# Six places instead of four for the experts' weight panels, and the context rows loaded later

### Which function is being tuned?

```python
def clamped_swiglu(hgu):
    gate, up = jnp.split(hgu, 2, axis=-1)
    gate = jnp.minimum(gate, SWIGLU_LIMIT)
    up = jnp.clip(up, -SWIGLU_LIMIT, SWIGLU_LIMIT)
    return gate * jax.nn.sigmoid(SWIGLU_ALPHA * gate) * (up + 1)

def first_block(x, c, ...):
    mod = silu(c) @ w_ada + b_ada                  # six rows: shift, scale, gate, twice
    x = x + gate1 * hybrid_mixer(modulate(x, norm1_w, shift1, scale1), ...)
    h = modulate(x, norm2_w, shift2, scale2)
    # routed_moe: for each token the four best experts by h @ w_router + b_router,
    # y = sum over them of gate_e * (clamped_swiglu(h @ w1[e] + b1[e]) @ w2[e] + b2[e])
    x = x + gate2 * routed_moe(h, ...)
    return rms_norm(x, final_norm_w)

def reference(x, c, ..., ctx_2, ...):
    x = first_block(x, c, ...)
    return second_block(x, c_2, ctx_2, ...)        # retention, MLP, neighbourhood attention, MLP
```

### What does the change do?

The panels get six places in a new order. The halves of `ring`, first and second before, are now second and fourth; `hid` stays third and `hT` becomes sixth. The first is put together of the second half of `yacc` and a block over `diag` and `gtmp`; the fifth of a block over `gateb[1]` and `lnrow[0]` and one over the tail of the constants, widened by 768 words, where the constants that are not used after the mixer now stand. For this the two gate rows change places, the final norm's row goes to `lnrow[1]`, and the output biases b2 are loaded into `tok[2]`; the context's rows therefore can't be loaded before the output biases have been used, in the first pair of experts, and they are now issued by GpSimd at that point.

```diff
-        return self.slots[slot][:, 4 * h:4 * h + 4, :]
+        return self.slots[slot][h]
...
-        slots = [ring[:, 0], ring[:, 1]]
-        wide = slots + [hid, hT]
+        wide = [halves(yacc[:, 2:4, :].rearrange("p a b -> p (a b)"), diag_gtmp[:, :]), halves(ring[:, 0]), halves(hid),
+                halves(ring[:, 1]), halves(gate_row, cst[:, tail:tail + 2048]), halves(hT)]
...
-        E = expert_sems("e_", 4)
+        E = expert_sems("e_", len(wide))
...
-        b2sb = gtmp.rearrange("p a b -> p (a b)")
+        b2sb = tok[:, 2, :]
...
-                if n == 24:
-                    rows_of("ctx_2", 2, ctx_in)
                 first_unit(n, words)
 
             loads = Count()
             pe_ = a["panels_e"]
-            sp.wait_ge(unit_used, len(order) - 2)
-            panel(pe_[0], loads, start=True)
-            sp.wait_ge(unit_used, len(order))
-            panel(pe_[1], loads, start=True)
-            for j in range(2, 4):
-                sp.wait_ge(tiles_free, j - 1)
-                panel(pe_[j], loads, start=True)
-            with turns(sp, pe_.shape[0] // 4 - 1, {loads: 4}) as i:
-                for j in range(4):
-                    panel(at(pe_, i * 4 + (4 + j)), loads)
+            for used, value in ((b2_go, 1), (unit_used, len(order) - 2), (tiles_free, 1), (unit_used, len(order)),
+                                (rows_ready, XT), (tiles_free, 2)):
+                sp.wait_ge(used, value)
+                panel(pe_[loads.n], loads, start=True)
+            with turns(sp, pe_.shape[0] // 6 - 1, {loads: 6}) as i:
+                for j in range(6):
+                    panel(at(pe_, i * 6 + (6 + j)), loads)
...
+            pool.wait_ge(b2_used, 1)
+            pool.dma_start(tok[:, 2:4, :], a["ctx_2"][0].rearrange("(t p) n -> p t n", p=P)).then_inc(ctx_in, 16)
...
                     if e == 1:
+                        if start:
+                            EM.settle()
+                            dve.memset(idle[:, 1:2], 0.0).then_inc(b2_used, 1)
                         places(indices, offsets)
```

More of the change, by code:

```diff
@@ L244 @@
 CONSTS, CONST_COLS = {}, 0
-for _name, _shape in (("ident", (P,)), ("upper", (P,)), ("strict", (P,)), ("lvl", (LEVELS, P)),
-                      ("lcount", (3 * P,)), ("swap", (P,)), ("dist", (2, SEQ)),
+for _name, _shape in (("ident", (P,)), ("upper", (P,)), ("strict", (P,)), ("swap", (P,)), ("dist", (2, SEQ)),
                       ("rope", (2, 2, SEQ)), ("iota", (P,)), ("tab_e", (3 * EXPERTS,)), ("tab_s", (3 * EXPERTS,)),
-                      ("tab_j", (1,))):
+                      ("tab_j", (1,)), ("lvl", (LEVELS, P)), ("lcount", (3 * P,))):
     CONSTS[_name] = (CONST_COLS, _shape)
@@ L302, in program @@
         xn = sb("xn", XT, D)
+        with ExitStack() as stages:
+            rows4 = stages.enter_context(nc.sbuf_tensor("rows4", [P, 4 * D], F32))
+        gate_row = rows4[:, D:3 * D]
         gateb = sb("gateb", 2, D)
         lnrow = sb("lnrow", 2, D)
-        cst = sb("cst", CONST_COLS)
+        tail = CONST_COLS - (LEVELS + 3) * P
+        cst = sb("cst", tail + 2048)
         def const(name):
@@ L329, in program @@
         scol = sb("scol", 4, KT)
+        with ExitStack() as stages:
+            diag_gtmp = stages.enter_context(nc.sbuf_tensor("diag_gtmp", [P, 2048], F32))
         diag = sb("diag", KT, P)
+        gtmp = sb("gtmp", 2, 512)
         stats = sb("stats", 4, 2, 6)
@@ L344, in program @@
         idle = sb("idle", 4)
-        gtmp = sb("gtmp", 2, 512)
         more_i = sb("more_i", 1, dt=I32)
@@ L389, in program, with halves @@
         units = ring.rearrange("p s k (h n) -> p (s k h n)", h=2).rearrange("p (u k n) -> p u k n", u=4, k=KT)
-        slots = [ring[:, 0], ring[:, 1]]
-        wide = slots + [hid, hT]
+        def halves(*parts):
+            if len(parts) == 1:
+                return [parts[0][:, 0:4, :], parts[0][:, 4:8, :]]
+            return [v.rearrange("p (k n) -> p k n", k=4) for v in parts]
+        wide = [halves(yacc[:, 2:4, :].rearrange("p a b -> p (a b)"), diag_gtmp[:, :]), halves(ring[:, 0]), halves(hid),
+                halves(ring[:, 1]), halves(gate_row, cst[:, tail:tail + 2048]), halves(hT)]
         def carve(start, *shape):
@@ L502, in program @@
         b1_go = sem("b1_go")
+        b2_used = sem("b2_used")
         b1_in = sem("b1_in")
@@ L640, in panel @@
             def panel(src, panels, start=False):
-                slot = panels.n % len(wide)
                 for h, used in enumerate((E["half0"], E["done"])):
@@ L645, in panel, with half_panel @@
                         sp.wait_ge(used, panels.at(1 - len(wide)))
-                    dst = wide[slot][:, 4 * h:4 * h + 4, :]
-                    sp.dma_start(dst, src[:, h * UNIT:(h + 1) * UNIT].rearrange("p (k n) -> p k n", k=4))\
-                        .then_inc(E["landed"][slot][h], 16)
+                    half_panel(src, panels.n % len(wide), h)
                 panels.n += 1
+            def half_panel(src, slot, h):
+                sp.dma_start(wide[slot][h], src[:, h * UNIT:(h + 1) * UNIT].rearrange("p (k n) -> p k n", k=4))\
+                    .then_inc(E["landed"][slot][h], 16)
             def rows_of(name, row0, arrived):
@@ L757, in _ @@
             pool.wait_ge(unit_used, 7)
-            pool.dma_start(cst[:, P:], a["consts"][:, P:]).then_inc(consts_in, 16)
+            pool.dma_start(cst[:, P:CONST_COLS], a["consts"][:, P:]).then_inc(consts_in, 16)
             pool.dma_start(smallw[:, :], a["smallw"]).then_inc(small_in, 16)
@@ L767, in _ @@
             pool.dma_start(b2sb[0:EXPERTS, :], a["b2"][0]).then_inc(b2_in, 16)
-            pool.dma_start(lnrow[:, 0, :], param_row(a["final_norm_w"], D)).then_inc(rows_in, 16)
+            pool.dma_start(lnrow[:, 1, :], param_row(a["final_norm_w"], D)).then_inc(rows_in, 16)
             pool.wait_ge(b1_go, 1)
@@ L2352, in _ @@
                 if i == 2:
-                    spread_gates(0, 2, (0,))
+                    step(copy(gmul[:, 0, :], mod(0, 2, 0)))
+                    spread_gate(gmul[:, 0, :], 1)
                 if i == 3:
                     step(copy(gmul[:, 0, :], mod(0, 5, 0)))
-                    spread_gate(gmul[:, 0, :], 1)
+                    spread_gate(gmul[:, 0, :], 0)
             S.settle()
@@ L2442, in gated_rows @@
                     dve.wait_ge(rows_full, c + 1)
-                step(tt(xn[:, t, cols], bank[4 + 2 * c + t][:, :], gateb[:, 0, cols], ALU.mult))
+                step(tt(xn[:, t, cols], bank[4 + 2 * c + t][:, :], gateb[:, 1, cols], ALU.mult))
                 step(tt(tok[:, t, cols], tok[:, t, cols], xn[:, t, cols], ALU.add))
@@ L2686, in _ @@
             for t in range(XT):
-                m = tt(yacc[:, t, :], yacc[:, t, :], gateb[:, 1, :], ALU.mult)
+                m = tt(yacc[:, t, :], yacc[:, t, :], gateb[:, 0, :], ALU.mult)
             step(m)
@@ L2720, in grown_rows @@
                     elif t < XT:
-                        m = stt(tok[:, t, :], tok[:, t, :], ALPHA, lnrow[:, 0, :], ALU.mult, ALU.mult)
+                        m = stt(tok[:, t, :], tok[:, t, :], ALPHA, lnrow[:, 1, :], ALU.mult, ALU.mult)
                     else:
```

### What does the profiler show before the change?

How to read it: one execution, slowest core, us unless ns; L and a number is a source line. 1 busy time by engine, 2 the same in 40 slices (tenths; PEclk the granted TensorE clock), 3 DMA queues, 4 the chain that set the end, 5 groups by cost and what they waited for, 6 DMA issues and landing times.

```text
span 2701.8 us, 44823 instructions
## 1 busy us (share of the span) xinstructions
PE 2523.0 (93%) x18354; PEld 1848.1 (68%) x18354; DVE 1311.8 (49%) x2754; ACT 500.3 (19%) x684; POOL 23.7 (1%) x43
## 2 busy tenths in 40 slices
PE   6997989999999999999979999998999998997998
PEld 5876745555555555555557777786888887775897
DVE  2445453333333333333354535346745557766876
ACT  1111110000000000000023122232222213332442
POOL 0000000000000000000000000000000000000000
PEclk8998989999999999999989999998999999998999
DMA  8877769999999999999953122121322222322652
GB/s 322 319 282 309 282 239 421 421 422 422 422 422 422 422 422 421 422 422 422 421 227 105 52 77 90 66 93 48 117 102 94 93 93 79 118 95 86 218 187 78
DMA packets 93787, 660.25 MB, mean 244 GB/s; under 512 B 10480, under 2 KB 11136, under 8 KB 15696
## 3 DMA queue, kind: packets, MB, share of 16 engines
q1 hardware_dynamic: 89632, 643.14, 60.1%
q0 software_dynamic: 4048, 15.56, 1.8%
HBM read 657.61 MB, written 1.05 MB: 244 GB/s over the span
## 4 chain that ended last, share of the span: by engine, by line
PE 78%; DMA 10%; DVE 8%; issue 2%; ACT 1%; SPq 0%; DVEq 0%; ACTq 0%
PE bank L185 21%; PE bank L1789 9%; PE bank L1770 9%; DMA hid<-in_panels_e 7%; PE bank L1657 6%; PE bank L1709 3%; PE bank L1643 3%; PE bank L1250 3%; PE bank L1549 3%; PE bank L1530 2%; DMA ring<-in_units_a 2%; PE bank L1113 2%; PE bank L1688 2%; PE bank L1866 1%; PE bank L1515 1%
## 5 line engine op out<-in xcount | busy, mean ns | idle before, releaser
L185 PE MATMUL bank<-ring,scratch 128*64 128x256 f32 x3264 | 378.0, 384 | 17.3 <-DVE scratch L2561 16.3
L185 PEld LDWEIGHTS bank<-ring,scratch 128*64 128x64 f32 x3264 | 226.4, 137 | 157.5 <-issue 27.6
L185 PE MATMUL bank<-hid,scratch 128*64 128x256 f32 x1632 | 193.8, 384 | 12.9 <-DVE scratch L2553 6.5
L185 PE MATMUL bank<-hT,scratch 128*64 128x256 f32 x1632 | 187.5, 383 | 0.0
L911 ACT ACTIVATE scratch<-scratch 128x256 f32<-128x256 f32 x68 | 28.3, 416 | 810.0 <-DVE scratch L2549 810.0
L185 PEld LDWEIGHTS bank<-hid,scratch 128*64 128x64 f32 x1632 | 113.0, 137 | 89.4 <-DMA hid<-in_panels_e 17.2
L185 PEld LDWEIGHTS bank<-hT,scratch 128*64 128x64 f32 x1632 | 112.6, 137 | 67.7 <-issue 15.9
L2553 DVE TENSOR_SCALAR scratch<-bank 128x256 f32<-128x256 f32 x68 | 28.9, 424 | 226.7 <-PE bank L185 226.7
L2907 DVE TENSOR_TENSOR w_lo<-ring,w_hi 128x2048 fp32r<-128x2048 f32 x46 | 105.4, 2291 | 67.9 <-ACT w_hi L1003 67.8
L2549 DVE TENSOR_SCALAR scratch<-bank 128x256 f32<-128x256 f32 x68 | 28.8, 424 | 206.2 <-PE bank L185 206.2
L1770 PE MATMUL bank<-hT_hi,w_hi 128*128 128x512 f32 (+1 forms) x352 | 126.2, 358 | 0.8 <-ACT mtmp L1014 0.8
(11 more groups left out here) (532 smaller groups left out, 4744.3 us busy)
## 6 DMA issues: line engine op xcount, KB each, us to landing
ring<-in_panels_e SPq DMA_DIRECT2D x204, 1024.0 KB, 16.4
hid<-in_panels_e SPq DMA_DIRECT2D x102, 1024.0 KB, 16.2
hT<-in_panels_e SPq DMA_DIRECT2D x102, 1024.0 KB, 16.1
ring<-in_units_a SPq DMA_DIRECT2D x88, 1024.0 KB, 7.3
ring<-in_panels_m SPq DMA_DIRECT2D x64, 1024.0 KB, 5.1
ring<-in_units_b SPq DMA_DIRECT2D x32, 1024.0 KB, 4.8
ring<-in_units_n SPq DMA_DIRECT2D x16, 1024.0 KB, 4.8
scratch<-in_nat_bias POOLq DMA_DIRECT2D x16, 512.0 KB, 3.8
```

The lines of the kernel that those rows point to most:

```text
L185: m = self.pe.matmul(b[s * rows:(s + 1) * rows, 0:cols], lhs(k), v[:, s * cols:(s + 1) * cols], start=(first and k == 0), stop=(k == KT - 1))
```

### How long did it take before?

| | |
|---|---|
| time, median of 3 runs (lowest to highest) | 2700.99 us (2697.96 to 2707.76) |
| profiled execution, its own time | 2703.77 us |
| its span | 2701.8 us |
| PE busy | 2523.0 us (93%) |
| DVE busy | 1311.8 us (49%) |
| ACT busy | 500.3 us (19%) |
| all DMA | 660.25 MB, mean 244 GB/s |
| expert panels | 408 halves of 1 MB |

### Did it help?

The kernel needs nearly the same time, 0.22% less.

The changed kernel took 2695.67 us (median of 20 runs, 2690.2 to 2701.25) against 2701.53 us (median of 20, 2696.1 to 2707.76): a ratio of 0.9978, 95% interval 0.9971 to 0.9985, so 5.9 us or 0.2% less. It is faster, clear of noise, and by less than half a per cent.

What follows compares the result with a forecast made beforehand. TensorE was to set the pace in the first expert pairs, later the panel transfers at 422 GB/s. Lead -9.9, context +2.5 and units -1.5 sum to -9 us: 2692 us, range 2687 to 2699 us.

Steps and rivals of the forecast that it cites:

- More places don't make the stream faster: Experts' stage: twelve panels of 2.10 MB at 422 GB/s take 59.6 us, the pair's time; two more places only lengthen the lead.
- Two panels of lead are worth 4.19 MB / 422 GB/s = 9.9 us: Before the experts: two more panels land while the DMA engines idle, so the stream ends 9.9 us earlier.
- The first waits come some pairs later, and the waits left are enough for the gain to be taken whole: Expert pairs: TensorE gains only 1.7 us per pair; all 17 lose roughly 20 us to waits, so 9.9 us fits.
- The context's rows cost 2.5 us in the stage: First pair of experts: 1.05 MB now travels inside the transfer-bound stage and puts the stream back by 2.5 us.
- The units' stage gives back 1.5 us for the context that left it: Wait for a unit, 9.92 us from 89.63 us: TensorE idles about 2 us there, 1 to 2 us given back.
- The first panels and the context's rows might delay the last units or the first pair: Before the experts: both on two queues at once cause delays, the longer lead is never filled, time ends at 2704 us.

### Why was the prediction right, and which term the runs do not bear out?

The main cause of the outcome is the lead, that is, how many panels have landed before they are needed. The experts' stage is bound by 204 panels that cross at 422 GB/s nearly without a gap, and two more of them now cross before it, in time in which the DMA engines had been idle. Below, the stage runs from the first transfer that waits for a used half panel to the start of the last gather's matmuls, inside one trace, and the 14 pairs are those from the third gather of a pair's tokens to the seventeenth. With the places cut back to four and everything else as changed, the kernel took 2703.9 us against 2697.48 us for the changed kernel on the same chip, and the stage 9.8 us more (1002.8 against 993.0 us). With all six places kept but not filled ahead of the experts, it took 2704.46 us, and the stage 8.9 us more. Against it stands the context: its rows, 1.05 MB, now cross inside the stage and cost about 2.5 us. Step by step:

- **More places don't make the stream faster.** Right. Both traces show 422 GB/s in the middle of the stage, and a pair with a wait in it takes 59.67 us in both, where TensorE alone would take 57.94 us. The Trainium skill, HBM Reference, section Specifications (TRN2), says that a core that streams alone is held by its 16 DMA engines to about 425 GB/s. By that rule the stage can't be shortened by depth, and the traces agree, with 422 GB/s while the DMA engines are busy all the time (a share of 1.01), whether four or six places stood behind it.
- **Two panels of lead are worth 4.19 MB / 422 GB/s = 9.9 us.** Right: 9.8 us between six and four places (10.0 us by the 14 pairs), 8.9 us when the lead alone is taken away (9.3 us). The idle time that was named for it was the wrong stretch, though: the prediction pointed to the share of 0.36 between 360 and 380 us, which is 0.37 now. The panels crossed between 320 and 340 us (0.50 before, 0.85 now) and between 340 and 360 us (0.58, now 0.73). It came out right because there was enough idle time there.
- **The first waits come some pairs later, and the waits left are enough for the gain to be taken whole.** Right: in the kernel before the first wait in the chain is for a transfer issued at 623 us, now for one issued at 861 us. That is 238 us or about four pairs later, and four pairs at 59.67 - 57.94 = 1.7 us each make 7 us, the lead gained less what the context took of it.
- **The context's rows cost 2.5 us in the stage.** Right, though there was ample lead when they crossed: with them moved behind the last panel the stage was 2.5 to 3.1 us shorter (2.3 to 2.4 us by the 14 pairs), and with four places and the context in the stage it was 2.1 us longer than in the kernel before (2.6 us). Lead is a stock: what is taken from it early is missing at the end.
- **The units' stage gives back 1.5 us for the context that left it.** Not borne out: this is the term that the traces don't show at its size. A wait for a unit (a block of the mixer's weights) was to shrink. In the one pair of traces it did, from 9.92 us to 8.71 us near 89 us, and the matmul behind it started 1.31 us earlier (98.38 us, 99.69 before). But later waits for units took most of it back. In the changed kernel's chain (DMA is a transfer that was waited for, PE the matmuls behind it):

```profile
227.51 8.46 DMA ring<-in_units_a
236.02 1.12 PE bank L1123 x32
237.16 10.19 DMA ring<-in_units_a
247.39 1.93 PE bank L1123 x32
```

  In the kernel before, TensorE came to the first of these two waits 1.20 us later (228.71 us), but the matmul behind it started only 0.52 us later (236.54 us), the one behind the second 0.40 us later (247.79 us), and the first transfer that waits for a used half panel 0.3 us later (376.41 us, now 376.11). Between 235 and 245 us the DMA engines are busy all the time in both kernels (1.01 before, 1.02 now). That this full stretch is what sets the landing there was only read from the traces and not tried. Nor can a term of 1 to 2 us be read from one pair of traces: in the five traces in which the context had left the units, that transfer came between 374.5 and 377.5 us, at 375.8 us in the mean, against 376.4 us in the single trace of the kernel before. Two of the five have no wait near 89 us, but one of 9.3 us near 70 us that the kernel before doesn't have.
- **The first panels and the context's rows might delay the last units or the first pair.** This was the strongest way to a time of 2704 us, and it didn't happen: the first gather started at 364.5 us, before at 365.0 us.

The sum of the stage, -9.9 + 2.5 = -7.4 us, met the traces: -7.7 us, and -8.3 us in a second trace of the changed kernel; by the 14 pairs -7.4 and -7.5 us. The whole was forecast at -9 us and measured at -5.9 us, between 4 and 8 us less by the interval. About one microsecond of the difference would be the units' term, if it gave back the 0.3 to 0.6 us that these traces show. The rest stays open. The stage's 7.7 us is at the edge of the interval; the profiled execution of the kernel before (2703.77 us) was 2.2 us above its median and that of the changed kernel (2696.11 us) 0.4 us above its own, so this pair of traces shows 1.8 us more than the medians do.

### What carries over to other kernels?

In a stage that is bound by a stream without gaps, more buffers are worth what they can take in before the stage, in time in which the DMA engines idle, divided by the stream's rate: here 4.19 MB at 422 GB/s, 9.9 us, measured 9.8 us. The same buffers, not filled ahead, gained nothing that the times show. Another transfer inside that stage costs its bytes at the same rate, even where nothing waits for a panel yet: here 1.05 MB cost 2.1 to 3.1 us. Moving it behind the last transfer shortened the stage, but what the whole kernel gains by that was not resolved. Measure such a gain between two events inside one execution. From the third gather of tokens to the seventeenth, two traces of the same kernel agreed to 0.1 us, while whole times scatter by 5 us either way.

### What did the runs show that was not expected?

Time from issue to landing says how long the queue is, not how fast the transfers are: with six places instead of four it rose from 16.45 to 26.5 us for the transfers that TensorE waited for, at an unchanged 422 GB/s. And a wait in the chain that starts early (a transfer issued at 902.71 us that took 26.5 us) costs only the part of it that TensorE doesn't fill with matmuls, here 59.67 - 57.94 = 1.7 us per pair.
